# A two-block transformer kernel: a shared first modulation, a new order in the context panels, and other PSUM banks at both feed-forward entries

## The chip, the cores and the metric

One core of a Trainium2 chip runs the whole program in one launch. The metric is the device time of one execution in microseconds (us). TensorE (PE in the profile, PEld for its weight loads), VectorE (DVE), ScalarE (ACT), GpSimd (POOL) and SyncE (SP, which issues the transfers) each run their own list of instructions in order and meet at semaphores.

## The reference

Two residual blocks on `x`, 1024 tokens of width 1024, in fp32. The first normalizes and modulates `x` and a 256-token context and projects both through one `w_in`:

```python
h = _modulate(_rms_norm(x, norm1_g[l]), sh1, sc1)
hc = _modulate(_rms_norm(ctx, norm1_g[l]), csh1, csc1)
q_a, k_a, v_a, q_b, k_b, v_b = _in_proj(h, w_in[l])
q_ac, k_ac, v_ac, q_bc, k_bc, v_bc = _in_proj(hc, w_in[l])
...
x_new = x + g1 * _merge(o_a, o_b, on_a[l], on_b[l], w_out[l])
h2 = _modulate(_rms_norm(x_new, norm2_g[l]), sh2, sc2)
x_new = x_new + g2 * _swiglu(h2, w_gate[l], w_up[l], w_down[l])
```

Keys and queries are then normalized per head of 64. Of the context only keys and values are needed. The second block has a gated spatial mixer and gated linear attention, and a feed-forward of its own:

```python
f = rmsnorm(h, pre_ff_g[l]) @ w_ff1[l]
f = jnp.square(jax.nn.relu(f)) @ w_ff2[l]
h = h + rmsnorm(f, post_ff_g[l])
```

## The kernel before

Every fp32 operand of a product is split into a high part (ScalarE copies it to fp32r, `hi`) and a low rest (VectorE subtracts, `lo`), and TensorE adds three products: hi·hi, hi·lo, lo·hi. So each tile and each weight panel passes ScalarE and then VectorE before TensorE may use it.

**The context panels.** After the first half of the modulation vector is made on the chip (`mod_cols`, `gain_cols`: one column per 128 features), the two context tiles, already divided by their roots, are transposed by TensorE (`pair_turn(0)`) into PSUM banks 4 to 7; VectorE multiplies and adds per feature (`pair_modulated`, L356, 8 instructions of 2 x 128 columns, one per group of 128 features); ScalarE and VectorE split the result (`pair_hi`, `pair_lo`, L366, L371). Then five weight panels (`CTX_COLS`, 256 columns each) run over the two context tiles in `pe_c`, `act_c`, `dve_c` and `pool_c` (the stage s = 0 to 4). Beside them the eight tiles of `x` are prepared in four pairs: ScalarE sums squares (`x_sums`, `sum_tile`, L298), GpSimd makes the roots and multiplies (`norm_tile`, `root_tile`, L286 to L310), TensorE turns the pair between the two tiles of panel s, VectorE modulates, and it is split. Per panel s, ScalarE's order is: split the next weight panel (`split_hi`, L388), `pair_hi(s)`, evict both context tiles with their squares (`heads_act`, L449 to L460), sum the next pair of `x`. VectorE's is: `split_lo` (L392), `pair_modulated(s)`, `pair_lo(s)`, scale the keys of the last panel by their head roots (`heads_scale`, L477), sum the head squares (L491). GpSimd makes the head roots of panel i (`pool_roots`, L509, L514) between two pairs of `x`, in the rows `hsum[0:2]`, `hms[0:2]`, `hrs[0:2]` for each panel anew.

A panel p may be split once its transfer landed and both tiles of panel p - 2 are done (`panel_used`); TensorE starts panel p at `w_lo_done` p + 1. SyncE loads panel p when an earlier one was split (`load_weights`). After panel 4 and the last pair TensorE goes on with nine panels over the eight tiles of `x` (`rows_pe`), and with each of the first eight two products for the second half of the modulation vector (`modx_pe_part`, L557), which wait for a transfer of `w_mod` that SyncE issues once panel 6 is split.

**The two feed-forward entries.** `seven()` builds both up products (`f1`: gate and up, 22 panels, tile names `swiglu_`; `f2`: 16 panels, `ff_`) after a scheme of seven products P1 to P7 per panel q instead of eight, over quarter matrices that are first mixed. VectorE makes each row tile (`modulate` L2139 in `f1`, `scale` L3067 in `f2`), subtracts quarters (`mix_first(j)`, L1432, L1434), TensorE transposes in blocks (`turn_block(g, j)`, L1408), ScalarE and VectorE split them (`block_hi` L1421, `block_lo` L1425). `turn_block(0, j)` waits for row 4 + j; `turn_block(1, 0)` for the first `block_lo`. `blocks_pe`, `blocks_act`, `blocks_dve`, `blocks_pool` are the written order of panel 0, which runs the products as FIRST = P1, P2, P3, P5, P7, P6, P4.

A product writes a PSUM bank (L1526 to L1528, 12 matmuls of 512 columns), and seven `join`s (L1567) of VectorE add the banks up; `JOINED` says after how many joins a product's bank is free. In panel 0 the banks are 0, 1, 7, 3, 0, 2, 4 for P1, P2, P6, P5, P7, P3, P4; from panel 1 on, product b of panel q takes bank (7q + b) % 4, and waits for the product that held it. So P1 of panel 1 takes bank 3 from P5 of panel 0, free after five joins. `tick_dve(q, b)` runs the joins of product b and then `weight_lo(q + 1, b)` (L1477).

## Time and profile before

| | us |
|---|---|
| median of 3 runs (lowest, highest) | 2479.37 (2477.46, 2480.46) |
| the profiled execution | 2477.62 |
| its span, first to last instruction | 2475.8 |
| PE busy | 2379.5 (96%) |
| DVE busy | 1547.9 (63%) |
| ACT busy | 1035.5 (42%) |
| POOL busy | 318.6 (13%) |
| mean granted TensorE clock | 0.986 of 2.4 GHz |

Busy is the sum of the times in which an engine had an instruction in work. With TensorE at 96% of the span, what can be saved is where TensorE stands idle, or runs at the lower of its two clock levels. A time won on TensorE early in the kernel counts at the end only if no later wait takes it back.

### The profile page before, as it was taken

How to read it: one execution, taken by the hardware profiler on the slowest of the kernel's cores; microseconds unless marked ns; L12 is line 12 of the kernel's file. 1: busy time of each engine (PE TensorE's matmuls, PEld its weight loads, DVE VectorE, ACT ScalarE, POOL GpSimd, SP SyncE). 2: the span in 40 equal slices, each digit the busy share in tenths (PEclk: the TensorE clock that was granted, in tenths of full speed). 3: DMA queues.
4: the chain of work that ended last, by engine and by line, in shares of the span. 5: the costliest groups of instructions: out<-in, count | busy, mean ns of one | idle time of the engine just before them, and what ended most of it. 6: DMA issues, size and time to landing. Idle time of an engine off the chain costs nothing. (4 is left out here: it accounts for less than half of the span.)

```text
span 2475.8 us, 41065 instructions
## 1 busy us (share of the span) xinstructions
PE 2379.5 (96%) x15692; PEld 2043.4 (83%) x15692; DVE 1547.9 (63%) x2621; ACT 1035.5 (42%) x1990; POOL 318.6 (13%) x325
## 2 busy tenths in 40 slices
PE   6899999999998999999999999999989999999998
PEld 4789888788897888888888898999977888888886
DVE  2633237778768777777678913234477777666677
ACT  2422237666424233233444531433345445444444
POOL 1575300000154000000000100022140000000002
PEclk9999999999999999999999999999999999999999
DMA  8233320000341223332666421111423444476553
GB/s 301 88 119 112 112 72 2 2 2 27 116 141 69 94 98 114 105 100 97 231 200 197 150 69 43 35 35 52 155 78 130 141 157 147 156 254 234 154 176 118
DMA packets 192812, 289.82 MB, mean 117 GB/s; under 512 B 11744, under 2 KB 114108, under 8 KB 192572
## 3 DMA queue, kind: packets, MB, share of 16 engines
q1 hardware_dynamic: 192636, 287.43, 34.8%
q8 instruction: 116, 1.90, 0.3%
q14 instruction: 60, 0.49, 0.1%
HBM read 221.05 MB, written 67.34 MB: 116 GB/s over the span
## 5 line engine op out<-in xcount | busy, mean ns | idle before, releaser
L407 PE MATMUL ps<-w_hi,ht_hi 128*128 128x256 f32 x1232 | 360.4, 293 | 11.9 <-DVE ht_lo L371 6.7
L408 PE MATMUL ps<-w_lo,ht_hi 128*128 128x256 f32 x1232 | 352.8, 286 | 0.0
L409 PE MATMUL ps<-w_hi,ht_lo 128*128 128x256 f32 x1232 | 352.6, 286 | 0.0
L407 PEld LDWEIGHTS ps<-w_hi,ht_hi 128*128 128x128 f32 x1232 | 240.8, 195 | 32.8 <-issue 21.6
L408 PEld LDWEIGHTS ps<-w_lo,ht_hi 128*128 128x128 f32 x1232 | 240.9, 196 | 0.5 <-issue 0.5
L409 PEld LDWEIGHTS ps<-w_hi,ht_lo 128*128 128x128 f32 x1232 | 240.6, 195 | 0.0
L1770 PE MATMUL ps<-ff_b_hi,ff_a_hi 128*128 128x512 f32 x448 | 174.5, 390 | 2.6 <-DVE ff_b_lo L1758 1.4
L1772 PE MATMUL ps<-ff_b_hi,ff_a_lo 128*128 128x512 f32 x448 | 174.3, 389 | 0.0
L1771 PE MATMUL ps<-ff_b_lo,ff_a_hi 128*128 128x512 f32 x448 | 174.3, 389 | 0.0
L286 POOL TENSOR_SCALAR msq<-sumsq 128x1 f32<-128x1 f32 (+1 forms) x26 | 12.9, 498 | 1003.2 <-ACT junk L298 648.9
L1526 PE MATMUL ps<-ht_hi,swiglu_w_hi 128*128 128x512 f32 x352 | 138.1, 392 | 3.4 <-DVE swiglu_gate L1567 3.4
L1731 ACT ACTIVATE ff_a_hi<-ff_a_raw 128x512 fp32r<-128x512 f32 x112 | 70.7, 631 | 165.7 <-PE ps L1772 148.8
L1473 ACT ACTIVATE swiglu_w_hi<-swiglu_stage 128x512 fp32r<-128x512 f32 x110 | 69.2, 630 | 165.6 <-PE ps L1528 153.6
L1528 PE MATMUL ps<-ht_hi,swiglu_w_lo 128*128 128x512 f32 x352 | 137.0, 389 | 0.0
L1527 PE MATMUL ps<-ht_lo,swiglu_w_hi 128*128 128x512 f32 x352 | 137.0, 389 | 0.0
L1756 DVE TENSOR_TENSOR ff_a_lo<-ff_a_raw,ff_a_hi 128x512 fp32r<-128x512 f32 x112 | 77.3, 690 | 90.0 <-ACT ff_a_hi L1731 89.8
L392 DVE TENSOR_TENSOR w_lo<-stage,w_hi 128x2048 fp32r<-128x2048 f32 x28 | 64.5, 2302 | 103.7 <-ACT w_hi L388 103.5
L1770 PE MATMUL ps<-swiglu_b_hi,swiglu_a_hi 128*128 128x512 f32 x308 | 120.5, 391 | 2.9 <-DVE swiglu_b_lo L1758 2.9
L1772 PE MATMUL ps<-swiglu_b_hi,swiglu_a_lo 128*128 128x512 f32 x308 | 119.9, 389 | 0.0
L1771 PE MATMUL ps<-swiglu_b_lo,swiglu_a_hi 128*128 128x512 f32 x308 | 119.8, 389 | 0.0
L837 ACT ACTIVATE probs<-masked,small 128x641 f32<-128x641 f32 (+3 forms) x128 | 112.1, 877 | 7.7 <-DVE small L924 5.6
L773 PE MATMUL ps<-ident,probs 128*128 128x128 f32 (+1 forms) x720 | 106.6, 283 | 1.0 <-DVE prob_t L932 1.0
(393 smaller groups left out, 6174.0 us busy)
## 6 DMA issues: line engine op xcount, KB each, us to landing
ff_a_raw<-ff_act_dram SPq DMA_DIRECT2D x112, 256.0 KB, 2.7
stage<-w_in SPq DMA_DIRECT2D x23, 1024.0 KB, 5.3
swiglu_a_raw<-swiglu_act_dram SPq DMA_DIRECT2D x77, 256.0 KB, 2.9
stage<-w_mod SPq DMA_DIRECT2D x16, 1024.0 KB, 5.5
ff_stage<-w_ff SPq DMA_DIRECT2D x16, 1024.0 KB, 5.7
ff_act_dram<-ff_act_sums SPq DMA_DIRECT2D x16, 1024.0 KB
ff_act_dram<-ff_acts SPq DMA_DIRECT2D x16, 768.0 KB, 5.9
swiglu_stage<-w_gate SPq DMA_DIRECT2D x11, 1024.0 KB, 6.3
```

The lines of the kernel that those rows point to most:

```text
L407: pe.matmul(bank, a, wh[:, k, :], start=(k == 0), stop=False)
L408: pe.matmul(bank, a, wl[:, k, :], start=False, stop=False)
L409: mm = pe.matmul(bank, b, wh[:, k, :], start=False, stop=(k == KT - 1))
L773: mm = pe.transpose(ps[0:rows, 4 + c // 4, (c % 4) * P:(c % 4 + 1) * P], probs[:, j, c * P:c * P + rows], ident[:, :])
L837: act.activation(probs_s[:, j, first:8 + CTX + width], masked_s[:, j, first:8 + CTX + width], ACT.Exp, bias=low, scale=-1.0, accum_out=den ...
L1526: pe.matmul(bank(q, b), w7_hi[w_at(q, b)][:, k, :], x_of(0, b, k), start=(k == 0), stop=False)
L1527: pe.matmul(bank(q, b), w7_hi[w_at(q, b)][:, k, :], x_of(1, b, k), start=False, stop=False)
L1528: mm = pe.matmul(bank(q, b), w7_lo[w_at(q, b)][:, k, :], x_of(0, b, k), start=False, stop=(k == 3))
L1756: dve.tensor_tensor(a_lo[r][:, :], a_raw[s % LOOK][:, :], a_hi[r][:, :].bitcast(F32), ALU.subtract).then_inc(f.a2_lo, 1)
L1770: pe.matmul(bank, a_hi[r][:, cols], b_hi[r][:, :], start=first, stop=False)
L1771: pe.matmul(bank, a_hi[r][:, cols], b_lo[r][:, :], start=False, stop=False)
L1772: return pe.matmul(bank, a_lo[r][:, cols], b_hi[r][:, :], start=False, stop=last)
```

## The change

Four edits, in the order of the program:

1. `pair_turn` puts both tiles' transposes of feature group k into bank 4 + k // 2, side by side; `pair_modulated` reads 256 columns in a row. Of the context pair VectorE takes groups 0 to 3 and ScalarE, in a new `pair_shared`, groups 4 to 7 with an Identity activation (bias and scale are columns). Of the pairs of `x` VectorE does all eight, as before.
2. In the stage of the context panels ScalarE's order becomes: `x_sums(0)`; then per s: split the next panel, `x_sums(s + 1)`, evict tile 0, `pair_hi(s)`, evict tile 1. VectorE sums the heads of tile 0 ahead of `pair_modulated`. The head roots get rows of their own per panel (`c_rows`); GpSimd makes them all behind the last pair of `x`, and VectorE's three scalings (`c_scales`) move into the first panel over `x`, ahead of its modulation part at tile 4.
3. At both entries P1 and P2 of panel 1 go to banks 5 and 6, which wait only for the last transposed block; the other products of panel 1 wait for other holders; and `weight_lo(1, P1)` and `weight_lo(1, P2)` move from panel 0's ticks to between the last `block_lo`s.
4. In `f1` the last eviction `merge(7, 3)` moves ahead of `mix_first(0)`; in `f2` `add(6)`, `scale(5)` and `add(7)` move ahead of `mix_first(0)`, and `mix_first(1)` behind `scale(6)`.

```diff
@@ -175,7 +175,7 @@
...
         vec_in, vec_turned, vec_ready, cols_done = early("vec_in"), early("vec_turned"), early("vec_ready"), early("cols_done")
-        y_made = early("y_made")
+        y_made, y_shared = early("y_made"), early("y_shared")
         modw_in = [early(f"modw_in{j}") for j in range(8)]
@@ -342,26 +342,44 @@
...
                 pe.wait_ge(y_made, i)
+                pe.wait_ge(y_shared, 1)
             for b in range(2):
...
                 for k in range(KT):
-                    mm = pe.transpose(ps[:, 4 + 2 * b + k // 4, (k % 4) * P:(k % 4 + 1) * P], rows[:, b, k * P:(k + 1) * P], ident[:, :])
+                    at_col = (2 * (k % 2) + b) * P
+                    mm = pe.transpose(ps[:, 4 + k // 2, at_col:at_col + P], rows[:, b, k * P:(k + 1) * P], ident[:, :])
                 mm.then_inc(tr_done, 1)
+        def pair_column(i, k):
+            which = 1 if i == 0 else 0
+            both = ps[:, 4 + k // 2, (k % 2) * 2 * P:(k % 2 + 1) * 2 * P].rearrange("p (b n) -> p b n", n=P)
+            return xn_pair[i % 2][:, :, k * P:(k + 1) * P], both, gain_cols[:, which, k:k + 1], mod_cols[:, which, k:k + 1]
+
+        def vector_share(i):
+            return 4 if i == 0 else KT
+
         def pair_modulated(dve, i):
-            which = 1 if i == 0 else 0
             dve.wait_ge(tr_done, 2 * i + 2)
-            both = ps[:, 4:8, :].rearrange("p (b a) (k n) -> p b (a k) n", b=2, n=P)
-            for k in range(KT):
-                done_y = dve.tensor_scalar(xn_pair[i % 2][:, :, k * P:(k + 1) * P], both[:, :, k, :], gain_cols[:, which, k:k + 1],
-                                           mod_cols[:, which, k:k + 1], ALU.mult, ALU.add)
+            for k in range(vector_share(i)):
+                dst, source, gain, shift = pair_column(i, k)
+                done_y = dve.tensor_scalar(dst, source, gain, shift, ALU.mult, ALU.add)
             done_y.then_inc(y_made, 1)
+
+        def pair_shared(act, i):
+            act.wait_ge(tr_done, 2 * i + 2)
+            act.wait_ge(cols_done, 2)
+            for k in range(vector_share(i), KT):
+                dst, source, gain, shift = pair_column(i, k)
+                done_y = act.activation(dst, source, ACT.Identity, bias=shift, scale=gain)
+            done_y.then_inc(y_shared, 1)
...
             act.wait_ge(y_made, i + 1)
+            if i == 0:
+                act.wait_ge(y_shared, 1)
             for b in range(2):
@@ -621,10 +639,46 @@
...
                     root_tile(pool, j, T_X, q_nat[:, j, :])
-                if i < 3:
-                    pool_roots(pool, C_PANELS[i], NC, i, NC * (i + 1))
+            pool.wait_ge(hsum_done, 3 * NC)
+            for s in range(3):
+                pool.tensor_scalar(c_rows(hms, s), c_rows(hsum, s), 1.0 / HD, EPS, ALU.mult, ALU.add).then_inc(hms_done, 1)
+            for s in range(3):
+                H = C_PANELS[s][2] // HD
+                pool.wait_ge(hms_done, s + 1)
+                half = neg_half[:, 0:NC * H].rearrange("p (t h) -> p t h", h=H)
+                pool.tensor_tensor(c_rows(hrs, s), c_rows(hms, s), half, ALU.pow).then_inc(hrs_done, 1)
             for s in range(3):
                 pool_gains(pool, C_PANELS[s], NC, NT, s)
+
+        def c_rows(x, s):
+            return x[:, NC * s:NC * s + NC, 0:C_PANELS[s][2] // HD]
+
+        def c_evict(act, s, j):
+            kind, col, width, _, _ = C_PANELS[s]
+            n, bank = NC * s + j, ps[:, 2 * (s % 2) + j, 0:PN]
+            act.wait_ge(dense_done, n + 1)
+            if kind == "v":
+                act.activation(row_tile(v_nat, NT + j, col, PN), bank, ACT.Copy).then_inc(dense_evac, 1)
+                return
+            if width < PN:
+                act.activation(row_tile(v_nat, NT + j, 0, A_KV), bank[:, A_KV:PN], ACT.Copy)
+            act.activation(row_tile(k_nat, NT + j, col, width), bank[:, 0:width], ACT.Copy)
+            if n >= 2:
+                act.wait_ge(hsum_done, n - 1)
+            act.activation(hsq[:, j, 0:width], bank[:, 0:width], ACT.Square).then_inc(dense_evac, 1)
+
+        def c_sum(dve, s, j):
+            kind, _, width, _, _ = C_PANELS[s]
+            if kind != "v":
+                dve.wait_ge(dense_evac, NC * s + j + 1)
+                dve.tensor_reduce(hsum[:, NC * s + j, 0:width // HD], hsq[:, j, 0:width].rearrange("p (h d) -> p h d", d=HD),
+                                  AX_X, ALU.add).then_inc(hsum_done, 1)
+
+        def c_scales(dve):
+            for s in range(3):
+                rows = head_rows(C_PANELS[s], NC, NT)
+                dve.wait_ge(hrs_done, s + 1)
+                dve.tensor_tensor(rows, rows, bcast(c_rows(hrs, s), 3, HD), ALU.mult).then_inc(hn_done, 1)
@@ -639,28 +693,26 @@
...
+            x_sums(0)
             for s in range(5):
                 split_hi(act, s + 1, (s + 1) % 2)
-                if s == 0:
-                    x_sums(0)
-                else:
-                    if s < 4:
-                        pair_hi(act, s, 2 * s - 2)
-                heads_act(act, C_PANELS[s], None, NC, NT, NC * s, NC * s, bank0=2 * (s % 2))
                 if s < 3:
                     x_sums(s + 1)
+                c_evict(act, s, 0)
+                if 1 <= s < 4:
+                    pair_hi(act, s, 2 * s - 2)
+                c_evict(act, s, 1)
             act.wait_ge(dense_done, D_X)
...
         def dve_c(dve):
-            last, n = None, 0
             for s in range(5):
                 split_lo(dve, s + 1, (s + 1) % 2)
+                c_sum(dve, s, 0)
                 if s:
...
                     pair_lo(dve, s, 2 * s - 2)
-                heads_dve(dve, C_PANELS[s], last, None, NC, NT, NC * s, NC * s, n)
-                last, n = (C_PANELS[s], n + 1) if C_PANELS[s][0] != "v" else (None, n)
+                c_sum(dve, s, 1)
@@ -1200,6 +1252,7 @@
...
             split_hi(act, 0, 0)
+            pair_shared(act, 0)
             pair_hi(act, 0, C_AT)
@@ -1247,6 +1300,8 @@
...
                 def mods(j, q=q):
+                    if q == 0 and j == 4:
+                        c_scales(dve)
                     m = 2 * q + (j - 4) // 2
@@ -1499,6 +1554,8 @@
...
                     return ps[:, (0, 1, 7, 3, 0, 2, 4)[b], :]
+                if q == 1 and b in (P1, P2):
+                    return ps[:, 5 + b, :]
                 return ps[:, (7 * q + b) % 4, :]
@@ -1514,8 +1571,10 @@
...
                         pe.wait_ge(f.kept, f0.kept + 1)
-                elif q == 1 and b < 4:
-                    pe.wait_ge(f.joined, f0.joined + JOINED[(P5, P7, P2, P3)[b]])
+                elif q == 1 and b in (P1, P2):
+                    pe.wait_ge(f.lo7, f0.lo7 + 24)
+                elif q == 1 and b < P4:
+                    pe.wait_ge(f.joined, f0.joined + JOINED[{P6: P2, P5: P3, P7: P5, P3: P7}[b]])
                 else:
@@ -1645,7 +1704,8 @@
...
                 if q + 1 < Q:
-                    weight_lo(dve, q + 1, b)
+                    if q or b not in (P1, P2):
+                        weight_lo(dve, q + 1, b)
                     if q and b in (P1, P2, P6, P5):
@@ -1938,9 +1998,14 @@
...
             f.weight_lo(dve, 0, P4)
-            for g in (3, 4):
-                for j in range(4):
-                    f.block_lo(dve, g, j)
+            for j in range(4):
+                f.block_lo(dve, 3, j)
+            f.block_lo(dve, 4, 0)
+            f.weight_lo(dve, 1, P1)
+            f.block_lo(dve, 4, 1)
+            f.weight_lo(dve, 1, P2)
+            f.block_lo(dve, 4, 2)
+            f.block_lo(dve, 4, 3)
             for q in range(f.Q):
@@ -2201,8 +2266,8 @@
...
             modulate(5)
+            merge(7, 3)
             f1.mix_first(dve, 0)
-            merge(7, 3)
             modulate(6)
@@ -3119,12 +3184,12 @@
...
             scale(4)
-            f2.mix_first(dve, 0)
             add(6)
             scale(5)
+            add(7)
+            f2.mix_first(dve, 0)
+            scale(6)
             f2.mix_first(dve, 1)
-            add(7)
-            scale(6)
             scale(7)
...
```

## Rows read from the trace of the kernel before

**Rows 1.** Waits of PE: line, releaser, us in total, times, longest

```profile
PE ps L407 <- DVE ht_lo L371: 6.7, 1, 6.7
PE ps L1408 <- DVE ff_rows L3067: 5.6, 2, 3.3
PE ps L407 <- DVE w_lo L392: 5.3, 3, 2.8
...
PE ps L1526 <- DVE ff_acts L1567: 3.4, 1, 3.4
PE ps L1526 <- DVE swiglu_gate L1567: 3.4, 1, 3.4
PE ps L348 <- POOL q_nat L310: 3.3, 2, 1.6
...
PE ps L557 <- DMA stage<-w_mod: 1.8, 1, 1.8
```

**Rows 2.** Stage of context panels: us, PE, PEld, DVE, ACT, POOL busy, PEclk, DMA

```profile
49.00:101.00 52.00, 42.57 (x305) 41.08 (x305) 34.06 (x46) 27.83 (x45) 39.75 (x30) 0.89 0.35 116
```

**Rows 3.** Timeline of DVE, context panels: start, us, line, tiles, count, idle before

```profile
42.82 3.71 DVE L356 TENSOR_SCALAR xn<-ps,gain_cols,mod_cols 128x256 f32<-128x256 f32 x8
...
71.49 0.74 DVE L491 TENSOR_REDUCE hsum<-hsq 128x4 f32<-128x256 f32 x2
75.00 2.29 DVE L392 TENSOR_TENSOR w_lo<-stage,w_hi 128x2048 fp32r<-128x2048 f32 x1 [2.76 <-ACT w_hi L388]
77.20 3.70 DVE L356 TENSOR_SCALAR xn<-ps,gain_cols,mod_cols 128x256 f32<-128x256 f32 x8
...
98.48 2.29 DVE L392 TENSOR_TENSOR w_lo<-stage,w_hi 128x2048 fp32r<-128x2048 f32 x1 [0.33 <-ACT w_hi L388]
```

**Rows 4.** Timeline of ACT, the same stage

```profile
46.56 2.00 ACT L366 ACTIVATE ht_hi<-xn 128x1024 fp32r<-128x1024 f32 x2 [14.21 <-DVE xn L356]
...
57.12 0.28 ACT L452 ACTIVATE v_nat<-ps 128x128 f32<-128x128 f32 x1 [2.26 <-PE ps L409]
...
69.70 0.36 ACT L457 ACTIVATE k_nat<-ps 128x256 f32<-128x256 f32 x1
...
70.75 1.07 ACT L298 ACTIVATE junk<-q_nat 128x1024 bf16<-128x1024 f32 x1
...
73.07 1.90 ACT L388 ACTIVATE w_hi<-stage 128x2048 fp32r<-128x2048 f32 x1
80.94 2.00 ACT L366 ACTIVATE ht_hi<-xn 128x1024 fp32r<-128x1024 f32 x2 [5.98 <-DVE xn L356]
...
96.01 0.64 ACT L449 ACTIVATE v_nat<-ps 128x256 f32<-128x256 f32 x2
```

**Rows 5.** Timeline of PE: first matmul of the context panels, first over x

```profile
49.02 0.55 PE L407 MATMUL ps<-w_hi,ht_hi 128*128 128x256 f32 x1 [6.68 <-DVE ht_lo L371]
...
100.91 0.38 PE L407 MATMUL ps<-w_hi,ht_hi 128*128 128x256 f32 x1 [1.15 <-DVE w_lo L392]
```

**Rows 6.** Timeline of DVE, first feed-forward entry and its panels 0 and 1

```profile
762.62 1.28 DVE L2139 SCALAR_TENSOR_TENSOR swiglu_rows<-swiglu_rows,swiglu_roots,mod 128x1024 f32<-128x1024 f32 x1 [0.44 <-POOL swiglu_roots L1385]
...
794.26 1.46 DVE L1567 TENSOR_TENSOR swiglu_gate<-swiglu_gate,ps 128x512 f32<-128x512 f32 x2
...
796.25 0.68 DVE L1567 TENSOR_TENSOR swiglu_gate<-swiglu_gate,ps 128x512 f32<-128x512 f32 x1
...
807.08 0.69 DVE L1567 TENSOR_TENSOR swiglu_acts<-swiglu_acts,ps 128x512 f32<-128x512 f32 x1 [0.70 <-PE ps L1528]
...
809.80 1.48 DVE L1567 TENSOR_TENSOR swiglu_acts<-swiglu_acts,ps 128x512 f32<-128x512 f32 x2 [0.70 <-PE ps L1528]
```

**Rows 7.** Timeline of DVE, second feed-forward entry

```profile
1827.69 1.28 DVE L3067 SCALAR_TENSOR_TENSOR ff_rows<-x_res,ff_roots,gain_g 128x1024 f32<-128x1024 f32 x1
...
1837.72 1.28 DVE L3067 SCALAR_TENSOR_TENSOR ff_rows<-x_res,ff_roots,gain_g 128x1024 f32<-128x1024 f32 x1 [0.93 <-POOL ff_roots L1385]
```

**Rows 8.** Timeline of POOL, second feed-forward entry

```profile
1827.86 1.16 POOL L2909 TENSOR_TENSOR sumsq<-o_ms 128x1 f32<-128x1 f32 x1
```

## The prediction, made before the changed kernel ran

> **What bounds the kernel now.** I read the page's busy times first: TensorE is busy 2379.5 of 2475.8 us, so only its idle time of some 96 us, and stretches at the low one of its two clock levels, can be won. Then the waits of TensorE [rows 1], which name the places: 6.7 us before the first context panel, 5.3 us for weight splits and 3.3 us for GpSimd's rows inside the context panels, 5.6 us for rows at the second feed-forward entry, and twice 3.4 us where a product of L1526 waits for a join. The reader is to see there that the change's four edits lie on just these lines. Last I read the timelines around each place, because a wait says who came last, not what was behind it. In the context stage TensorE works 42.57 of 52.00 us at a mean clock of 0.89 [rows 2], VectorE 34.06 and ScalarE 27.83: no engine is full, so a chain that alternates between engines sets the pace.
>
> **Edit 1, the shared context modulation.** Before the first panel, VectorE runs eight instructions in 3.71 us, 0.464 each [rows 3]; ScalarE's split starts at 46.56, TensorE at 49.02 [rows 4, 5]. VectorE now runs four: 1.86 us, done at 44.68. ScalarE's four run beside it. Identity with two column operands is in no row; the nearest is the 128x256 copy out of PSUM, which took 0.36 us [rows 4], so four take at most 4 x 0.36 = 1.44 us and end at 44.3, ahead of VectorE. Bounds: it gains 1.85 us, or, if an Identity took twice that copy, ScalarE ends at 45.7 and the gain is 0.8. I take 1.85, being nearest to the copy: the new bank layout puts ScalarE's groups in banks 6 and 7 and VectorE's in 4 and 5, so they do not meet.
>
> One rule of the Trainium skill speaks against that. In "ScalarE: Activation LUTs", section "What ACT_TABLE_LOAD costs", an activation costs some 0.19 us plus 0.833 ns an element, each column operand 0.09 more, with 0.09 overlapped: an estimate from it is 0.49 us for each Identity, 2.06 for four, done at 44.9, after VectorE. By that the gain is 1.6 and the sum 0.2 us smaller. No row here shows an Identity.
>
> For the x pairs VectorE still runs eight; I cost the contiguous PSUM read at nothing, bounded by 0.05 us an instruction to either side (it is 256 elements, as before).
>
> **Edit 2, the order in the context panels.** Before, VectorE's weight split came round in 13.15 us a panel. Its links [rows 3, 4]: modulation 77.20 to 80.94 = 3.74; ScalarE's split of the pair 1.91 (67.79, one cycle ahead of 80.94, to 69.70); both evictions 69.70 to 70.75 = 1.05; sums of the next pair of x 70.75 to 73.07 = 2.32; weight split on ScalarE until VectorE starts, 73.07 to 75.00 = 1.93; VectorE's weight split 75.00 to 77.20 = 2.20. Together 13.15. The change takes the sums of x and one of two evictions out of this ring: they now lie behind the weight split, beside VectorE's.
>
> New ring, step by step. The eviction of panel 0's second tile began at 57.12 [rows 4]; it shifts by 1.85 to 55.27 and lasts 0.53 (half of 1.05). ScalarE then splits panel 2 at once (before, the sums of x stood between): VectorE starts its part 1.93 later, at 57.73. ScalarE's sums of x (2.32) and eviction of tile 0 (0.53) end at 60.5; VectorE's head sum, half of 0.74 [rows 3], ends at 60.85, and it modulates until 64.59. Then 1.91 + 0.53 + 1.93: VectorE splits panel 3 at 68.96; ScalarE's sums and eviction end at 71.7, the head sum at 72.1, the modulation at 75.8; the pair's split, eviction and weight split again, and VectorE splits panel 4 at 80.2. Now no sums of x and no head sum stand in the way: 2.20 on it modulates, from 82.4 to 86.1; the pair's split ends at 88.0, a value tile's eviction (half of 0.64 [rows 4]) at 88.36, and panel 5's split reaches VectorE at 90.3. TensorE's first matmul over x came 2.43 us behind that point before (98.48 to 100.91 [rows 3, 5]): now at 92.7 instead of 100.9, **8.2 us, edit 1 included.** Bounds for both edits: 5 us, if a wait that I set at nothing comes back in each of three rounds, and 10.
>
> TensorE itself asks 42.57 us in this stage [rows 2], from 47.2 to 89.8 with as much slow clock as before; that is under 92.7, so it is not the bound. GpSimd's waits of 3.3 us go: it no longer stands behind the head sums, its 39.75 us [rows 2] start three to four us earlier, and each pair is ready before its turn. What is moved: `x_sums(0)` passes the split of panel 1, which on VectorE then ends at 53.2 (46.6 + 2.32 + 1.93 + 2.29); panel 1 is due when panel 0 ends, at 55.3. SyncE's next loads wait for that split, 0.5 us longer than before; the panel they bring is due on ScalarE only at 67. The three head scalings (under 2 us) leave VectorE's ring and lie in the first panel over x, where VectorE waits for TensorE; GpSimd's gains follow them and have half that panel as cover; without it they would cost those 2 us. The 1.8 us wait for `w_mod` [rows 1] stays, since the split of panel 6 follows x's start by the same links. It also hides a slow clock at the start over x.
>
> **Edit 3, banks 5 and 6 for P1 and P2 of panel 1.** They wait for five and four joins now; five are done at 794.26 + 1.46 = 795.7 [rows 6], and TensorE stood 3.4 us [rows 1]. Banks 5 and 6 are free once the last block is split, for which P4 of panel 0 waits anyway. Next is P6, two products later (2.72 each, the distance of two joins [rows 6]): it wants one join and its own weights, P5 after it six joins, ended at 796.25 + 0.68 = 796.9, and earlier now, as two weight splits left the ticks. P5 comes at about 792.4 + 3 x 2.72 = 800.6. So nothing is late next. The two moved splits fall into gaps of VectorE between the last blocks. Gain 3.4 at each entry, **6.8**; bounds 4 (some of it handed on) and 6.8.
>
> **Edit 4, the order of rows.** VectorE's work stays the same, only its idle time ahead of the last row goes: 0.44 us [rows 6] and 0.93 us [rows 7], where GpSimd's root came late. TensorE's blocks follow VectorE from there on, so the larger wait for rows, 5.6 us, goes only by that much: an earlier row 5 lets P2 start earlier, and then the blocks wait for VectorE again. At the second entry a GpSimd instruction issued at 1827.86 ended with VectorE's, at 1827.69 + 1.28 = 1828.97 [rows 7, 8]: tightly packed VectorE holds up the very roots it needs, so a part of it may stay. I take 0.4 and 0.8, **1.2**; bounds 0 and 2.
>
> The Trainium skill, "SBUF — State Buffer", section "SBUF: two separate sides", says that VectorE with two SBUF inputs and GpSimd lock each other out for a whole instruction. The trace agrees in that one row; by the rule alone every step of the root chain could lose up to 1.28 us, and edit 4 would bring nothing, 1.2 us off the sum.
>
> **Sum.** 8.2 + 6.8 + 1.2 = 16.2 us off the profiled execution of 2477.62, which is 2461.4. It stood 1.75 below the median of its three runs, 2479.37, so the forecast in those terms is 2463.2.
>
> **Rivals.** (A) The bank wait is handed on: P6 or P7 of panel 1, or P1 of panel 2, waits for joins that have not moved 3.4 us. For it: the joins come forward by less than TensorE does. Against: the slack of some 3.7 us counted above. Sum 9.4, 2470.0. (B) The ring in the context panels keeps half of its gain because TensorE, back at the low clock after the idle stretches that remain, delays a pair's turn. For it: clock 0.89 [rows 2]. Against: 3 us of room. Sum 12.1, 2467.3. (C) The change does not do what it says: the start over x comes early, but the wait for `w_mod` grows from 1.8 us to 10, and the entries' gains are handed on too; within 0.2%, 2478. Against: that transfer follows a split that moves along. (D) Slower: VectorE's modulation, which stands in the ring three times with eight instructions, gets dearer because both tiles now come out of one bank. It would have to cost 0.68 us more per instruction (16.2 / 24) to use up the gain; at three times 0.464 it gives 22 us, 2485. Nothing in the rows speaks for it.
>
> **How the numbers follow.** Forecast 0.76, A 0.09, B 0.07, C 0.04, D 0.04. 0.2% is 5 us, about what can be told from no change. Faster: forecast, A and B, 0.92; same 0.04; slower 0.04. The likeliest case alone spans its bounds: 10 + 6.8 + 2 = 18.8 us off, 2460.6, and 5 + 4 + 0 = 9, 2470.4. The runs before spread by 1.5 us to either side of their median, and fewer idle stretches may leave more of the high clock than I count; so the range is 2458 to 2470, and holds the time in some 85 of 100 cases.
>
> **What would show it.** L356 before the first panel as four instructions with ScalarE's four beside them, and the first L407 at about 47.2. VectorE's weight splits some 11.2, 11.2 and 10.1 us apart, the first L407 over x near 92.7, no wait on L310. No wait of L1526 for L1567. The waits of L2139 and L3067 for GpSimd smaller, the blocks 0.4 and 0.8 us earlier than the shift. The forecast is wrong if TensorE shows new waits in panel 1 or 2 of an entry, or at the first L557 more than about 2 us.

## The result, and the profile after

The changed kernel took 2457.26 us, the median of four runs (2455.62 to 2458.28), against 2479.1 for the kernel before in the same comparison: ratio 0.9912, 95% interval 0.9894 to 0.9929. That is faster by 21.8 us, where 16.2 were forecast; the time lies 0.7 us below the low end of the range. Over all runs of this study the median is 2479.1 us in 46 executions of the kernel before (2474.87 to 2483.75) and 2458.2 in 12 of the kernel after (2455.62 to 2463.35), a gain of 20.9. The profiled execution took 2455.62 us, with a span of 2453.8 and a mean granted clock of 0.991.

The lines that TensorE waits on, in the kernel after (line, releaser, us in total, times, longest):

```profile
PE ps L425 <- DVE w_lo L410: 5.9, 3, 2.5
PE ps L1463 <- DVE ff_rows L3132: 5.4, 3, 2.4
PE ps L425 <- DVE ht_lo L389: 5.0, 1, 5.0
...
PE ps L1463 <- DVE swiglu_rows L2204: 1.9, 1, 1.9
...
PE ps L575 <- DMA stage<-w_mod: 0.7, 1, 0.7
```

Against [rows 1], and against one more line of the kernel before:

```profile
PE ps L1408 <- DVE swiglu_rows L2139: 2.6, 1, 2.6
```

The wait for joins is gone at both entries, and no other wait of the second panel has come in its place; the wait for rows at the first entry fell from 2.6 to 1.9; the wait for GpSimd's rows in the context panels is gone; 6.7 us ahead of the first context panel are 5.0. The wait for weight splits grew from 5.3 to 5.9, so TensorE still runs behind the chain of the other engines there.

The start: VectorE's four instructions, ScalarE's four, ScalarE's split of the pair, TensorE's first matmul of the context (timelines: start, us, engine, line, tiles, count, idle before):

```profile
43.13 1.90 DVE L365 TENSOR_SCALAR xn<-ps,gain_cols,mod_cols 128x256 f32<-128x256 f32 x4
```
```profile
43.19 1.93 ACT L373 ACTIVATE xn<-ps,mod_cols,gain_cols 128x256 f32<-128x256 f32 x4 [11.11 <-DVE gain_cols L1289]
45.21 2.00 ACT L384 ACTIVATE ht_hi<-xn 128x1024 fp32r<-128x1024 f32 x2
```
```profile
47.67 0.55 PE L425 MATMUL ps<-w_hi,ht_hi 128*128 128x256 f32 x1 [5.02 <-DVE ht_lo L389]
...
93.41 0.38 PE L425 MATMUL ps<-w_hi,ht_hi 128*128 128x256 f32 x1 [2.38 <-DVE w_lo L410]
```

ScalarE ends last, 45.12 against 45.03: its Identity takes 0.48 us. The context panels take 93.41 - 47.67 = 45.7 us where they took 51.9 [rows 5].

VectorE's weight splits in the context panels of the kernel after, and one whole round of the ring between them:

```profile
57.65 2.29 DVE L410 TENSOR_TENSOR w_lo<-stage,w_hi 128x2048 fp32r<-128x2048 f32 x1 [1.51 <-ACT w_hi L406]
60.48 0.42 DVE L674 TENSOR_REDUCE hsum<-hsq 128x4 f32<-128x256 f32 x1 [0.53 <-ACT hsq L668]
60.81 3.70 DVE L365 TENSOR_SCALAR xn<-ps,gain_cols,mod_cols 128x256 f32<-128x256 f32 x8
65.64 2.36 DVE L389 TENSOR_TENSOR ht_lo<-xn,ht_hi 128x1024 fp32r<-128x1024 f32 x2 [1.13 <-ACT ht_hi L384]
67.92 0.41 DVE L674 TENSOR_REDUCE hsum<-hsq 128x4 f32<-128x256 f32 x1
68.94 2.29 DVE L410 TENSOR_TENSOR w_lo<-stage,w_hi 128x2048 fp32r<-128x2048 f32 x1 [0.60 <-ACT w_hi L406]
...
80.20 3.00 DVE L410 TENSOR_TENSOR w_lo<-stage,w_hi 128x2048 fp32r<-128x2048 f32 x1 [0.60 <-ACT w_hi L406]
...
90.97 2.29 DVE L410 TENSOR_TENSOR w_lo<-stage,w_hi 128x2048 fp32r<-128x2048 f32 x1 [0.66 <-ACT w_hi L406]
```

In the kernel before, two more of these splits stood beside those of [rows 3]:

```profile
61.84 2.29 DVE L392 TENSOR_TENSOR w_lo<-stage,w_hi 128x2048 fp32r<-128x2048 f32 x1 [3.79 <-ACT w_hi L388]
...
88.15 2.29 DVE L392 TENSOR_TENSOR w_lo<-stage,w_hi 128x2048 fp32r<-128x2048 f32 x1 [2.50 <-ACT w_hi L388]
```

The distance of the splits is 11.29, 11.26 and 10.77 us where it was 13.16, 13.15 and 10.33, and from the second on VectorE waits at most 0.66 us for ScalarE ahead of a split. So two rounds are shorter by 1.9 us each, and the third, with a split of 3.00 us, is 0.4 longer. The rest of the gain lies ahead of the first round: from the first matmul of the context to the first of these splits it takes 10.0 us (9.9 to 11.2 in the five traces below) where it took 12.8 (12.8 to 13.4); of this, 2.3 us are ScalarE's sums of `x`, which no longer stand between the eviction of panel 0 and the split of panel 2. The modulation keeps its 3.70 us for eight: rival D has no place.

To place the gain I cut the program at ten events of TensorE and compared four traces of the kernel before with five of the kernel after (us, lowest to highest; the last column is what the forecast took off there):

| stretch | before | after | gain | forecast |
|---|---|---|---|---|
| wait ahead of the first context matmul | 6.67-6.68 | 5.02-5.03 | 1.65 | 1.85 |
| first context matmul to first over x | 51.9-52.5 | 45.6-46.2 | 6.2 | 6.35 |
| to the first transposed key | 238.7-241.3 | 238.6-241.3 | 0 | 0 |
| to the first product of entry 1 | 411.8-412.1 | 411.9-413.3 | 0 | 0 |
| to its last transposed block | 33.4 | 32.7 | 0.7 | 0.4 |
| to the end of its up products | 407.4 | 403.7-403.8 | 3.7 | 3.4 |
| to the last row of the mixer | 519.6-521.1 | 519.5-519.6 | 0-1.5 | 0 |
| to the first product of entry 2 | 107.3-109.2 | 107.2-109.1 | 0 | 0 |
| to its last transposed block | 38.0 | 37.1 | 0.85 | 0.8 |
| to the end of its up products | 294.6-294.8 | 289.5 | 5.2 | 3.4 |
| to the end | 319.4-319.5 | 319.4-319.5 | 0 | 0 |

What repeats in every trace adds up to 1.65 + 6.2 + 0.7 + 3.7 + 0.85 + 5.2 = 18.3 us; the mean spans of these traces differ by 18.7. The largest difference to the forecast is the last row but one.

### The profile page after: what moved, and what is told of

Its sections match the earlier page's. It is cut to its first block and busy times, and to the rows that moved or that the text cites. A ratio compares the mean times of both kernels' runs of the same rounds, so it can differ in the third digit from the quotient of the medians.

```text
span 2453.8 us, 41051 instructions
## 1 busy us (share of the span) xinstructions
PE 2370.6 (97%) x15692; PEld 2035.6 (83%) x15692; DVE 1545.2 (63%) x2617; ACT 1037.1 (42%) x1994; POOL 321.6 (13%) x325
## 5 line engine op out<-in xcount | busy, mean ns | idle before, releaser
L425 PEld LDWEIGHTS ps<-w_hi,ht_hi 128*128 128x128 f32 x1232 | 237.9, 193 | 31.6 <-issue 20.9
```

The source lines that it names most:

```text
L425: pe.matmul(bank, a, wh[:, k, :], start=(k == 0), stop=False)
```

## Experiments

**One edit undone at a time.** Four kernels, each the kernel after less one edit, run together; the kernel after was not run beside them, so their losses are counted from its first median, 2457.26. Theory: the terms of the forecast, seen stretch by stretch; rivals as the expectations name them.

`a1_vector_alone` lets VectorE do all eight groups of the context pair again:

```diff
-            return 4 if i == 0 else KT
+            return KT
...
-            pair_shared(act, 0)
...
```

> The changed kernel with edit 1 taken back: VectorE modulates all eight groups of the context pair, in the new bank layout. Between the traces before and after, the first L407 (L425) moved 1.35 us and VectorE's modulation began 0.31 us later, so the share itself is worth 1.66. Theory 1 (idle time alone): the kernel is 1.7 us slower than the changed one, about 2458.9. Theory 2 (idle time and the clock that falls in it): as the context stage is held by the ring of ScalarE and VectorE and TensorE waits there anyway, the clock adds nothing; also 1.7. Rival (the share bought nothing, the ring absorbs it): 0.

2460.33 us, 3.1 above the kernel after. TensorE's wait ahead of the context is 6.67 again, so the edit is worth 1.65. The rest of the 3.1 is not its own: this trace has 1.2 us more in the mixer (520.7 against 519.5), which no edit touches, and 1.3 more from the first product to the last block of entry 1 (34.1 against 32.7).

`a2_old_order` puts back the old order of ScalarE, VectorE and GpSimd in the context panels:

```diff
...
             for s in range(5):
                 split_hi(act, s + 1, (s + 1) % 2)
...
+                heads_act(act, C_PANELS[s], None, NC, NT, NC * s, NC * s, bank0=2 * (s % 2))
                 if s < 3:
                     x_sums(s + 1)
-                c_evict(act, s, 0)
...
```

> The changed kernel with edit 2 taken back: ScalarE, VectorE and GpSimd in the old order in the context panels. Theory 1: the ring costs 13.15 us a panel again, the first matmul over x comes 6.2 us later than in the changed kernel (at 99.6), and the end 6.2 us later, 2463.5. [...]

2465.91 us, 8.7 above. The context panels take 51.9 us again, 6.2 more than in the first trace of the kernel after. The keys start 8.0 later: besides the 6.2, the context began 1.0 later (48.70 against 47.67), and 0.8 lie in the panels over x, where `w_mod` was later (1.6 us of wait against 0.7); that comes and goes with the executions (below). No stretch at the low clock followed that wait.

`a3_old_banks` puts back the banks, their waits and the two weight splits:

```diff
-                if q == 1 and b in (P1, P2):
-                    return ps[:, 5 + b, :]
...
```

> The changed kernel with edit 3 taken back: panel 1 takes the old banks and VectorE the old order of its weight splits. Theory 1: two waits of 3.4 us return, 6.8 us slower, 2464.1. Theory 2: each wait of 3.4 us can also drop the clock to 1.2 GHz for 3 to 3.4 us, 1.5 to 1.7 us more where it does: 6.8 to 10.2 slower, 2464 to 2467.5, and the trace shows low clock in panel 1 at one entry at least.

2469.45 us, 12.2 above: much more than the forecast's 6.8. Its entries take 409.0 and 294.7 us where the kernel after takes 403.8 and 289.5, that is 5.2 at each. Both waits are 3.4 us, as before. The rest is not put down to the banks: in this trace the blocks too took longer, 34.1 us at the first entry and 39.6 at the second (32.7 and 37.1 in the kernel after), while the kernel before and `b3_banks_alone` below, which differ by edit 3 alone, have the same blocks (33.4 and 38.0). What is beside them is in the windows of the first entry of this kernel (us, PE busy, granted clock, DMA share, GB/s):

```profile
785.00:790.00 5.00, 2.30 (x7) 0.83 0.00 0
790.00:795.00 5.00, 5.00 (x20) 0.83 0.63 204
```

In the 5 us with the wait, and in the 5 us after it, in which TensorE is busy throughout, the mean clock is 0.83: a stretch of some 3.4 us at the low one of the two levels, 1.2 GHz. The kernel before has it at the second entry (first view), and not at the first (second view):

```profile
1861.70:1866.00 4.30, 2.79 (x14) 1.00 0.00 0
1866.00:1871.00 5.00, 1.60 (x6) 0.85 0.02 5
1871.00:1876.00 5.00, 5.00 (x20) 0.81 0.36 84
```

```profile
787.70:795.00 7.30, 3.29 (x15) 1.00 0.00 0
795.00:800.00 5.00, 4.12 (x18) 1.00 0.02 5
```

`a4_old_rows` puts back the order of rows at both entries:

```diff
+            f1.mix_first(dve, 0)
             merge(7, 3)
-            f1.mix_first(dve, 0)
```

> The changed kernel with edit 4 taken back: the old order of evictions, rows and first differences at both entries. By the milestones of the two traces edit 4 moved the last transposed block 0.6 us at the first entry and 0.8 at the second. Theory 1: 1.4 us slower, 2458.7. Theory 2: the row waits at the second entry are 5.6 instead of 5.4 us, the clock is low in either; again 1.4, at most 2. Rival (edit 4 carries the unexplained rest): 4 or more.

2460.51 us, 3.2 above. First product to last block takes 33.4 and 38.1 us again, so 0.7 and 0.9 belong to the edit; a single kernel's median does not resolve the rest.

The four losses add to 27.2 us, more than the whole change gives; counted from the 2458.2 us of all runs of the kernel after they add to 23.4. So something that is not the edits' own moves the medians by one to three us.

**Is the fall of the clock what the bank wait costs beyond its length?** `f_fill_before` is the kernel before with 14 idle matmuls (nobody reads their sums) into a free bank where the wait for the join is; nothing is ready earlier:

```diff
+            for _ in range(14):
+                pe.matmul(ps[:, 5, :], ht_hi[:, 0, 0:P], ht_hi[:, 0, 0:512], start=True, stop=True)
             for q in range(1, f.Q):
```

> The kernel before with 14 idle matmuls (3.2 us of TensorE, a bank that nobody reads) put into the wait of 3.4 us ahead of panel 1 at both entries; nothing is made earlier. Theory 2: TensorE is not idle there, so the clock never falls in panel 1 and the kernel is faster by 1.7 us for every entry at which it fell before: 0 to 3.4, about 2477. Theory 1: no gain, 2479, or up to 0.3 slower.

2477.4 us in ten runs, ratio 0.9992 (0.9982 to 1.0002): the whole cannot tell. The second entry can: 293.2 us from the last block to the end of the up products, 1.5 less than the 294.7 before, and its windows have no low clock:

```profile
1867.00:1872.00 5.00, 4.78 (x21) 1.00 0.01 2
1872.00:1877.00 5.00, 5.00 (x23) 1.00 0.37 81
```

The first entry, which had none, stays at 407.4. So with the idle time gone the clock did not fall there in this trace, where it fell in all four traces of the kernel before, and 1.5 us are the price of the fall. The other 3.7 are the wait: 3.40 idle in the view, and some 0.3 in which TensorE drains and fills. In this trace the idle matmuls and the 0.22 us that were left take 3.55 us:

```profile
1867.24 0.39 PE L1528 MATMUL ps<-ff_t_hi,ff_w_lo 128*128 128x512 f32 x1
1867.46 3.33 PE L1895 MATMUL ps<-ht_hi 128*128 128x512 f32 x14
1871.02 0.47 PE L1526 MATMUL ps<-ht_hi,ff_w_hi 128*128 128x512 f32 x1 [0.22 <-DVE ff_acts L1567]
1871.33 0.40 PE L1527 MATMUL ps<-ht_lo,ff_w_hi 128*128 128x512 f32 x1
1871.56 0.40 PE L1528 MATMUL ps<-ht_hi,ff_w_lo 128*128 128x512 f32 x1
```

The reader is to see that a matmul is recorded as 0.39 while the next one starts 0.23 later: the last 0.16 of it lies beside its successor only if there is one, and the first one behind a wait takes 0.31 to its successor.

`b3_banks_alone` is the kernel before with the change's banks alone (the reverse of the diff of `a3_old_banks`):

> The kernel before, with the change's banks at both feed-forward entries alone (banks 5 and 6 for the first two products of the second panel, two weight splits moved ahead). Theory (the wait of 3.4 us costs its own time at each entry and, at the second, TensorE's fall to the low clock level behind it as well): from the last split block to the end of the up products 403.7 us at the first entry and 289.5 at the second, where the kernel before took 407.5 and 294.6; the whole 8.5 to 9 us faster than before, some 2470.5 us. Rival (the term of the forecast: only the wait goes, 3.4 us twice): 404.1 and 291.3, the whole 6.8 us faster. From the last up product of the first entry to the last row of the mixer no edit does anything: if the 521.0 us of the kernel before were its own and not its clock's chance, they stay 521.0 here, and the 519.5 that five of the six kernels with at least two more edits took is due to those; if it is chance or due to an earlier start, 519.5 may come here too.

2468.97 us against 2478.54 on the same chip, ratio 0.9962 (0.9949 to 0.9976), 9.6 us. The interval holds both expectations; the trace parts them: 403.7 and 289.5 us, a gain of 3.7 + 5.2 = 8.9. The theory stands. The mixer took 519.6.

**What carries the ring of the context panels?** `s_sums_behind` is the kernel after with the sums of x back behind the second eviction:

```diff
-                if s < 3:
-                    x_sums(s + 1)
                 c_evict(act, s, 0)
...
                 c_evict(act, s, 1)
+                if s < 3:
+                    x_sums(s + 1)
```

> The kernel after, with one thing put back: ScalarE's sums of the next pair of x stand again behind the second eviction of each context panel, ahead of the weight split of the next panel but one. Theory (the chain of VectorE and ScalarE sets the pace, and the sums of x were a link of it, 2.32 us in each of three rounds): VectorE's weight splits stand 13 us or more apart in the first two rounds where it had 11.3, and from the first matmul of the context to the first over x it takes 50 to 52 us where the kernel after took 45.7 to 46.2; the whole is 4 to 6 us slower than the kernel after. Rival (what helped was GpSimd's head roots taken out of its loop, which stay out here): 45.7 to 46.5 us, and the whole within 1.5 us of the kernel after. A second rival (the eviction divided in two, with the pair's split between, carried most of it): 47 to 48 us.

2464.6 us, ratio to before 0.9941 (0.9927 to 0.9954). The context panels take 99.59 - 48.34 = 51.25 us, and VectorE's splits:

```profile
61.13 2.33 DVE L410 TENSOR_TENSOR w_lo<-stage,w_hi 128x2048 fp32r<-128x2048 f32 x1 [3.79 <-ACT w_hi L406]
74.10 2.33 DVE L410 TENSOR_TENSOR w_lo<-stage,w_hi 128x2048 fp32r<-128x2048 f32 x1 [2.88 <-ACT w_hi L406]
87.06 2.33 DVE L410 TENSOR_TENSOR w_lo<-stage,w_hi 128x2048 fp32r<-128x2048 f32 x1 [2.88 <-ACT w_hi L406]
```

They stand 12.97 us apart, and in both rounds VectorE waits 2.9 us for ScalarE. So of the 6.2 us the place of the sums carries 5.2, and the rest of the edit, which this kernel keeps (the eviction in two parts, GpSimd's head roots and VectorE's scalings moved out), together 1.0. Both rivals fall. A round is only 0.2 us shorter than before: the divided eviction takes 0.53 out of the ring, as forecast, and the head sum of tile 0, which now stands ahead of the modulation, puts 0.33 back. The whole is 6.3 us above the kernel after; its mixer took 522.4 us, which no edit touches.

**What of the rest is chance?** The two kernels again, unchanged:

> The kernel before, unchanged, for a second trace. Theory 2 (the clock falls in steps of 3.4 us behind idle time, partly by chance): waits in the same places, but the low-clock stretches in the mixer (1590), behind the first w_mod (118) and in panel 1 of either feed-forward may come or go, 1.7 us each; the total of low clock stays near 60 us, and the wait for the first w_mod lies between 0 and 2.5 us. Theory 1: the same stretches as in the first trace, 66 us.

> The changed kernel, unchanged, for a second trace. Theory 2: no low clock in panel 1 of either feed-forward and none in the context panels behind the first, since no idle time is left there; the others come and go; total 40 to 50 us. First L425 over x 45.7 us behind the first of the context panels again. Theory 1: the same as the first trace.

> The kernel before once more, unchanged, for the stretches that no edit touches. If they are its own: 521.0 us from the last up product of the first entry to the last row of the mixer, the wait for the first load of w_mod between 0.6 and 1.9 us by that transfer's chance, and 294.6 us of the second entry with a stretch of some 3.4 us at the low clock behind its wait of 3.4 us. If they are chance, one of them comes out at the kernel after's 519.5, 238.7 or 291.

> The kernel after once more, unchanged: 45.7 to 46.2 us from the first context matmul to the first over x, 403.7 and 289.5 us at the two entries, if these belong to the change; from the last up product of the first entry to the last row of the mixer 519.5 us if that is this kernel's own, 521 in some of its executions if it is chance.

> The kernel before, unchanged. From the last up product of the first entry to the last row of the mixer: 521.0 us and some 10 us at the low clock if that belongs to it, 519.5 and 6.8 us if its three executions so far were chance. The two entries 407.5 and 294.6 us, the context panels 52 us.

> The kernel after, unchanged. From the last up product of the first entry to the last row of the mixer: 519.5 us and 6.8 us at the low clock if that belongs to it, 521.0 and some 10 us if its three executions so far were chance. The two entries 403.8 and 289.5 us, the context panels 46 us.

> The kernel after, unchanged, in more timed runs. If what its traces show segment by segment is all (18.2 us that repeat, some 1 us of chance on top), the difference of the medians to the kernel before is 18 to 20 us; if the timed runs of the first comparison stand, 21 to 22.5 us.

Spans of 2475.6, 2474.6 and 2473.1 us before; 2455.7, 2456.4, 2456.8 and 2457.5 after. `after_timed` is 2458.96 in five runs, against 2480.09: ratio 0.9919 (0.9906 to 0.9933). That is a gain of 21.1 us, on the side of the first comparison and not of the 18 to 20 that the stretches would give, though the interval holds both. In these nine traces the rows of the table in which an edit lies repeat within 0.6 us; in other kernels a row of blocks came out 1.3 to 2.4 us longer (34.1 in `a1_vector_alone`, whose edit lies elsewhere, 39.6 in `a3_old_banks`). The expectation that the kernel after has no low clock in the context panels behind the first failed: its second trace has 0.83 over the window 80:90, and took 46.2 us there. Two other rows of the table do not repeat. From the first matmul over x to the keys the first trace of before had 241.3 us, its others 238.7; the third trace of after had 241.3 itself. Both executions had a late `w_mod` (1.8 and 1.7 us) with a stretch at the low clock right behind it, here of after's third (`a3_old_banks`, with a wait of 2.3 us, had none):

```profile
105.00:110.00 5.00, 3.26 (x30) 1.00 0.60 200
110.00:115.00 5.00, 5.00 (x37) 0.66 0.51 168
115.00:120.00 5.00, 5.00 (x47) 1.00 0.12 42
```

And in the mixer the kernel before took 521.0 to 521.1 three times and 519.6 in its fourth trace; the kernel after 519.5 to 519.6 in all five. The difference is one stretch at the low clock, where TensorE had been busy without a gap by the profile. First trace of the kernel before, then its fourth, then the first of after:

```profile
1550.00:1590.00 40.00, 40.00 (x300) 1.00 0.09 27
1590.00:1600.00 10.00, 10.00 (x63) 0.66 0.34 105
```

```profile
1550.00:1590.00 40.00, 40.00 (x300) 1.00 0.09 27
1590.00:1600.00 10.00, 10.00 (x74) 0.83 0.34 105
```

```profile
1540.00:1580.00 40.00, 40.00 (x302) 1.00 0.12 35
1580.00:1590.00 10.00, 10.00 (x74) 0.83 0.21 75
```

To see whether the time since the start decides it, `d_shift` and `d_shift2` (one kernel, run twice) begin the context later, with 95 idle matmuls in the kernel after:

```diff
+            pe.wait_ge(w_hi_done, 1)
+            for _ in range(95):
+                pe.matmul(ps[:, 0, :], w_hi[:, 0, 0:P], w_hi[:, 0, 0:512], start=True, stop=True)
             pe_c(pe)
```

> The kernel after with 95 idle matmuls (their sums are written over) ahead of the first context panel, so that it begins some 18 us later and everything behind lies about where the kernel before has it. Theory (the low stretches in the mixer come by the time since the start): 521.0 us from the last up product of the first entry to the last row of the mixer. Rival (by what the kernel itself did before): 519.5. Either way the entries keep 403.8 and 289.5 us.

> The same kernel a second time, since one execution may hit either value by chance: 521.0 us again if the time since the start decides, 519.5 again if not; one of each leaves chance.

520.8 and 520.7 us, where the kernel after has 519.5: as the theory has it. Both had three stretches of some 3.4 us at the low clock in this part, one of them near 1400 us, and the kernel before had three whenever it took 521; with two, the kernels before and after took 519.5 to 519.6. But the kernel before, not shifted, came to 519.6 once, `b3_banks_alone`, which begins this part between the two, took 519.6 too, and `a1_vector_alone`, which begins it within 0.2 us of `again_after3` with its 519.6, took 520.7. So it is not fixed by the kernel, and the time since the start alone does not decide it; what does stays open.

**Can the clock be kept up at the start?** `w_warm_context` and, in five rounds, `w_warm_timed` are the kernel after with 19 such idle matmuls in the wait ahead of the context.

> The changed kernel with 19 idle matmuls (4.3 us) put into the wait of 5.0 us ahead of the first context panel. Theory 2: the clock stays at 2.4 GHz into panel 0, whose two tiles end 1.7 us earlier; the ring then starts from ScalarE, which is free for the second eviction only at about 54.0 (it was 55.2), so the start over x comes 1.2 us earlier, about 2456. Theory 1: nothing changes. Rival: the matmuls outlast the wait and cost up to 0.5 us.

> The kernel after with 19 idle matmuls ahead of the first context panel (their sums are written over). Theory (the stage's 2.4 us stay won): 2 to 2.5 us faster than the kernel after on the same chip. Rival (what is won at the start is given back in stretches at the low clock further on, as its first trace had them): within 1 us of the kernel after, or slower.

The context panels took 43.8 us in both traces, 2.2 less than in the kernel after, at a full clock (here `w_warm_timed`):

```profile
48.44:92.24 43.80, 37.42 (x305) 35.90 (x305) 32.63 (x43) 27.59 (x45) 41.36 (x29) 1.00 0.43 143
```

The whole was not faster: 2459.58 and 2460.9 us, the second beside 2458.96 for the kernel after on the same chip. Both traces show low stretches near 470 and 1390 us, which the kernel after did not have in the traces taken beside them; one other of its five, `again_after3`, has the one near 470. The windows at 465 and 1385 us, of `w_warm_timed` and then of the kernel after (`after_timed`):

```profile
465.00:475.00 10.00, 7.99 (x82) 0.83 0.01 2
1385.00:1395.00 10.00, 8.01 (x31) 0.83 0.59 177
```

```profile
465.00:475.00 10.00, 8.00 (x99) 1.00 0.01 2
1385.00:1395.00 10.00, 7.84 (x41) 1.00 0.63 195
```

What was won at the start was lost there: against `after_timed` the trace of `w_warm_timed` is 2.0 us longer ahead of entry 1, 2.4 in the mixer and 1.3 in the blocks of entry 2. That one causes the other is not shown. No version here beats the kernel after.

## Why the prediction was wrong

The direction and the place of every edit were right; the time fell 0.7 us outside the range. The first comparison gave 5.6 us more than the forecast's 16.2. Of these 2.1 belong to one term, mis-sized and with its bound set too low, and the other terms are off by 0.3 at most and cancel; 3.5 lie in no edit, and their cause stays open (last point).

- **Edit 3, the step that failed**: "Gain 3.4 at each entry, 6.8; bounds 4 (some of it handed on) and 6.8." It measured 3.7 + 5.2 = 8.9. I took the idle time in the view of waits for all that a wait can cost, and so made it the upper bound too. The runs showed two more things beside it: 0.3 us of drain and fill at each wait, and at the second entry 1.5 us of TensorE's work behind the wait at the low clock (`f_fill_before` takes away that part alone, `b3_banks_alone` gives all 8.9). The granted clock in the windows of the trace before showed it, 0.85 and 0.81; I had read the clock of the context stage only. The Trainium skill prices such a fall: in "TensorE: Matmul & The Clock Gate", section "HAM oscillation — how this bites in real kernels", the penalty is half of the throttled time. An estimate by it for 3.4 us is 1.7; the traces show 1.5. Of the rivals, A did not come: nothing in panel 1 or 2 waits anew. Nor did B and C: the context panels gave 6.2 us, and the wait for `w_mod` is 0.7 us.
- **Edit 1**: 1.65 us for 1.85. "Four take at most 4 x 0.36 = 1.44 us": they took 1.93. The nearest row was a copy without column operands. By the Trainium skill, "ScalarE: Activation LUTs", section "What ACT_TABLE_LOAD costs", each column operand adds some 0.09 us, and the prediction's estimate from it was 0.49 us each and a gain of 1.6. The trace, with 0.48 and 1.65, agrees with it and not with my "at most".
- **Edit 2**: 6.2 us for 6.35. The ring came out link by link: splits forecast at 57.73, 68.96 and 80.2, found at 57.65, 68.94 and 80.20. That the first one agrees is in part luck: the context began at 47.67 instead of 47.2, and the first split came 10.0 us behind it where 10.5 were forecast and the five traces have 9.9 to 11.2. The two rounds, 11.29 and 11.26 for 11.23, were sized right. The third split took 3.00 us for 2.29, so the next came at 90.97 for 90.3, and x at 93.41 for 92.7. That TensorE's own time is "under 92.7, so it is not the bound" was only half true: kept at a full clock, the stage is 2.2 us shorter still.
- **Edit 4**: 0.7 and 0.85 for 0.4 and 0.8; of the first I had priced VectorE's idle 0.44 us alone. The Trainium skill, "SBUF — State Buffer", section "SBUF: two separate sides", has VectorE with two SBUF inputs and a GpSimd operation that reads SBUF lock each other out for a whole instruction. The trace agrees at one place: at the second entry GpSimd's L1438 took 1.28 us instead of 0.19 beside a VectorE instruction of 1.28. At another it does not: a VectorE split with two inputs in SBUF was held 0.7 us beside a GpSimd row of some 3 us (last section). What the prediction worked out from the rule, that edit 4 would then bring nothing, did not come: the rows moved earlier all the same.

```profile
1810.82 0.19 POOL L1438 TENSOR_SCALAR ff_means<-ff_sums 128x1 f32<-128x1 f32 x1 [0.87 <-ACT junk L1434]
...
1815.85 1.28 POOL L1438 TENSOR_SCALAR ff_means<-ff_sums 128x1 f32<-128x1 f32 x1
```
```profile
1815.80 1.28 DVE L3124 SCALAR_TENSOR_TENSOR x_res<-q_nat,rstd,x_res 128x1024 f32<-128x1024 f32 x1 [0.44 <-POOL rstd L2978]
```

- **What no edit did.** The edits add up to 18.3 us for 16.2. With them alone the time would have been some 2460.8 us, inside the range; the first comparison gave 21.8, all runs 20.9, so only a further 2.6 to 3.5 us put the time below 2458. The forecast's reserve for that, "more of the high clock than I count", had no place, and under the 18.8 us and the spread of 1.5 it was worth some 1 us. In the first pair of traces (22.0) 2.5 us lie ahead of the keys, which both unchanged kernels showed either way, and 1.6 in the mixer, which the kernel before showed either way and the kernel after in none of its five traces. The mean spans of the traces differ by 18.7 us only: the four traced executions of the kernel before took 2476.6 us on the mean, 2.5 below the median of its 46. So most of the remaining 2.6 us lies in executions that left no trace, and what it is can't be read. On the mean of the traces TensorE spent some 66 us of the span at the low level before (62 to 69) and 51 after (44 to 57), so fewer waits do seem to leave it less often there; how much of the 2.6 us that is, and how much chance, is open. Adding 1.75 us for the profiled run's distance from the median was harmless: after's stood 1.64 below its own.

## What to carry to other kernels

Price a wait of TensorE by its idle time, and then read the granted clock in the windows just behind it: a fall there is part of the price, and the upper bound of the gain must hold it. The same wait of 3.4 us had such a fall at the second entry in all four traces of the kernel before and at the first in none, so read each place by itself. In a ring of two engines write down each link and take out the ones that need not stand between a result and its next use; their durations come out of the round nearly one for one. Compare stretches between fixed events in several traces of both kernels before a few us of the whole are put down to an edit.

## What the runs showed of the hardware that was not expected

- The low clock came in stretches of some 3.4 us (0.66 granted over 5.00 us) or two of them (0.66 over 10.00), and in the mixer it came with TensorE busy 10.00 of 10.00 us by the profile, and 40.00 of the 40.00 before.
- Idle matmuls kept the clock at 1.00 where they stood (43.8 us instead of 46.0 for the context panels), and still the whole was no faster (2460.9 against 2458.96).
- VectorE's weight split at 80.20 took 3.00 us for 2.29, begun 0.26 us behind GpSimd's first row of a pair; GpSimd's pair of rows at 69.33 took 7.44 us for 5.68, begun 0.39 behind a split, which kept its 2.29. VectorE's split was held some 0.7 us, not for GpSimd's whole row of some 3 us (half of 5.97):

```profile
60.35 5.68 POOL L310 TENSOR_SCALAR q_nat<-q_nat,rstd 128x1024 f32<-128x1024 f32 x2
...
69.33 7.44 POOL L310 TENSOR_SCALAR q_nat<-q_nat,rstd 128x1024 f32<-128x1024 f32 x2
...
79.94 5.97 POOL L310 TENSOR_SCALAR q_nat<-q_nat,rstd 128x1024 f32<-128x1024 f32 x2
```
